# Eleven attention batches of 1,024 score columns instead of fourteen, and values of several batches in one stretch

### What does this kernel compute?

```python
h = rms_norm(x, mix_norm[l])
(a_q, a_ckv, a_iq, a_ik, a_iw, b_u, c_q, c_kv_cmp, c_kv_sel, c_kv_win, c_gate,
 merge_gate) = jnp.split(h @ w_in[l], offsets, axis=-1)
...
# A (DSA), per block of 128 queries, 8 heads of 64, one shared key and value head
score = einsum('bqhs,bqh->bqs', relu(logits), iwb)        # 4 indexer heads
score = where(key_pos <= t, score, NEG)
_, sel = lax.top_k(score, 64)
p = masked_softmax(einsum('bqhd,bqkd->bhqk', qb, k[sel]), sel <= t)
o = einsum('bhqk,bqkd->bqhd', p, v[sel])
...
# C (NSA), 8 heads over 2 groups of keys and values
p_c = masked_softmax(s_c, m_c) * any(m_c)                 # 15 compressed blocks
p_s = masked_softmax(s_s, tok <= t)                       # selected blocks
p_w = masked_softmax(s_w, m_w)                            # window
o = gate[0] * p_c @ v_c + gate[1] * p_s @ v_s + gate[2] * p_w @ v_w
...
g_a, g_b, g_c = split(sigmoid(merge_gate), 3)
merged = g_a * (y_a @ proj_a[l]) + g_b * (y_b @ proj_b[l]) + g_c * (y_c @ proj_c[l])
x = x + merged @ w_out[l]
```

### What was edited?

For the first 128 queries (`qt` 0) the two batches of four heads by 128 keys become one of eight heads by 128 keys, for the selected, window and DSA kinds. Every batch but the compressed ones then has 1,024 score columns, and there are 11 instead of 14, so the steps 9 to 11 have no new batch. The values come in four stretches (after the chunks of steps 2, 4, 7 and 10) instead of in eight. The last two DSA sums are kept in separate columns of the same PSUM tile, so both are split one after the other. The top-k rounds move: one into the opening after the first products of the GELU, and two into steps 5 and 6, where a compressed batch is masked or weighed.

```diff
@@ -83,21 +83,21 @@
 KC = K_BAND + len(WINDOWS) * BANDC
-def _nsa(qt):
-    return [("sel", qt, 0), ("sel", qt, 1), ("win", qt, 0), ("win", qt, 1), ("cmp", qt, 0)]
-
-
-BATCHES = _nsa(0) + _nsa(1) + [("dsa", qt, g) for qt in range(2) for g in range(2)]
+BATCHES = [
+    ("sel", 0, 0), ("win", 0, 0), ("cmp", 0, 0),
+    ("sel", 1, 0), ("sel", 1, 1), ("win", 1, 0), ("win", 1, 1), ("cmp", 1, 0),
+    ("dsa", 0, 0), ("dsa", 1, 0), ("dsa", 1, 1)]
 NB = len(BATCHES)
 STRIP, STRIPS = 32, 4
 CMP_W = 16
-VALUE_GROUPS = [(0, 1), (2, 3), (4,), (5, 6), (7, 8), (9,), (10, 11), (12, 13)]
-VALUES_AT = {1: 0, 3: 1, 4: 2, 6: 3, 8: 4, 9: 5, 11: 6}
+VALUE_GROUPS = [(0,), (1,), (2,), (3, 4), (5, 6), (7,), (8,), (9, 10)]
+VALUES_AT = {2: (0, 1, 2), 4: (3,), 7: (4, 5), 10: (6, 7)}
 GROUP_END = {("nsa", 0): 3, ("nsa", 1): 6, ("dsa", 0): 7, ("dsa", 1): 8}
 NG = len(VALUE_GROUPS)
-SLOT_FREE = {5: 1, 7: 2, 10: 4, 12: 5}
+SLOT = {0: 0, 1: 1, 3: 2, 4: 3, 5: 0, 6: 1, 8: 2, 9: 0, 10: 1}
+SLOT_FREE = {5: 1, 6: 2, 8: 4, 9: 5}
 LEAD = 2
 WARM_UP = 2
 KEEP_WARM = 8
...
@@ -110,7 +110,8 @@
 def heads_of(b):
-    return 8 if BATCHES[b][0] == "cmp" else 4
+    kind, qt, _ = BATCHES[b]
+    return 4 if kind != "cmp" and qt else 8
 TURN_BANK = {
...
@@ -120,13 +121,6 @@
 TURN_AT = {n: i for i, n in enumerate(TURNS)}
 TURN_NO = {n: sum(TURN_BANK[m] == TURN_BANK[n] for m in TURNS[: i + 1]) for i, n in enumerate(TURNS)}
 PER_BANK = [sum(b == k for b in TURN_BANK.values()) for k in range(4)]
-
-
-def slot_of(b):
-
-    kind, qt, g = BATCHES[b]
-    pair = next(n for n, group in enumerate(x for x in VALUE_GROUPS if len(x) == 2) if b in group)
-    return 2 * (pair % 2) + g
 def trunk(nc, x_in, pos_in, stream, small_in, w1_in, const_in, final_in, out):
...
@@ -784,7 +779,8 @@
                 def split_o(branch, tok, dst, ks):
                     act.wait_ge(values_done, l * NG + GROUP_END[branch, tok])
-                    act.activation(by_strips(dst, ks, tok), strip_sums, ACT.Copy).then_inc(t_hi_done, 1)
+                    col = P if (branch, tok) == ("dsa", 1) else 0
+                    act.activation(by_strips(dst, ks, tok), strip_sums(col), ACT.Copy).then_inc(t_hi_done, 1)
                 for f in range(3):
...
@@ -873,15 +869,15 @@
                                 f"qd{j}", qdT[:, 2 * j : 2 * j + 2, :].rearrange("p a t -> p (a t)"),
                                 turn_bank(f"qd{j}")[:, :],
                             )
-                    if k in (5, 10):
-                        split_o("nsa", k // 10, ychi, 0)
+                    if k in (3, 8):
+                        split_o("nsa", k // 8, ychi, 0)
                     if k + LEAD < NB:
                         exps(k + LEAD)
                 split(l, at, 25)
                 split_o("dsa", 0, xhi, 4)
+                split_o("dsa", 1, xhi, 4)
                 split(l, at, 26)
                 split(l, at, 27)
-                split_o("dsa", 1, xhi, 4)
                 split(l, at, 28)
                 split(l, at, 29)
                 split(l, at, 30)
...
@@ -1199,17 +1195,17 @@
                                 f, f, const[:, K_VALID + qt : K_VALID + qt + 1], gate, ALU.mult, ALU.mult))
                         else:
                             then(dve.tensor_tensor(f, f, gate, ALU.mult))
-                    own = cmp_probs if kind == "cmp" else probs[:, slot_of(b), :]
+                    own = cmp_probs if kind == "cmp" else probs[:, SLOT[b], :]
                     turned = cmp_probsT if kind == "cmp" else own
                     p = own[:, 0 : nh * w].rearrange("p (h k) -> p h k", k=w)[:, :, 0:n]
                     then(dve.tensor_tensor(p, p, f.unsqueeze(2).to_broadcast([P, nh, n]), ALU.mult))
                     dve.transpose(turned[:, 0 : nh * w], own[:, 0 : nh * w]).then_inc(turned_probs, 1)
-                def split_o(n_hi, tok, dst_hi, dst_lo, ks):
+                def split_o(n_hi, tok, dst_hi, dst_lo, ks, col=0):
                     dve.wait_ge(t_hi_done, l * 10 + n_hi)
                     dve.tensor_tensor(
-                        by_strips(dst_lo, ks, tok), strip_sums, by_strips(dst_hi, ks, tok).bitcast(F32), ALU.subtract
+                        by_strips(dst_lo, ks, tok), strip_sums(col), by_strips(dst_hi, ks, tok).bitcast(F32), ALU.subtract
                     ).then_inc(o_drained, 1)
                 def split_y(name, n_hi, dst_hi, dst_lo, ks):
...
@@ -1270,6 +1266,7 @@
                 then(dve.tensor_tensor(hid_t, hid_v, hid_v, ALU.mult))
                 then(dve.tensor_scalar(hid_t, hid_t, 0.044715, 1.0, ALU.mult, ALU.add))
                 dve.tensor_tensor(hid_t, hid_t, hid_v, ALU.mult).then_inc(gelu_inner, 1)
+                topk_round()
                 split(l, at, 11)
                 dve.wait_ge(gelu_tanh, l + 1)
                 dve.scalar_tensor_tensor(hid_t, hid_t, 1.0, hid_v, ALU.add, ALU.mult).then_inc(gelu_done, 1)
...
@@ -1283,7 +1280,6 @@
                 mark_drained(dve.tensor_tensor(
                     own_v, turn_bank("cmpo")[:, 64:192].rearrange("p (g d) -> p g d", g=2), own, ALU.mult), "cmpo")
                 mask_and_max(1)
-                topk_round()
                 for j in range(2):
                     dve.wait_ge(t_hi_done, l * 10 + j + 1)
                     for g in range(2):
...
@@ -1295,20 +1291,22 @@
                     mark_drained(ins, f"yb{j}")
                 for k in range(12):
                     c, tok = Z_CHUNKS + k // 2, k % 2
-                    weigh(k + 1)
-                    if k in (5, 10):
-                        split_o(3 + k // 10, k // 10, ychi, yclo, 0)
-                    if k == 8:
+                    if k + 1 < NB:
+                        weigh(k + 1)
+                    if k in (5, 6):
+                        topk_round()
+                    if k == 6:
                         selection_bias()
                     if k + LEAD < NB:
                         mask_and_max(k + LEAD)
                     split(l, at, 2 * c + 1 + tok)
-                    if k in (6, 7):
-                        topk_round()
+                    if k in (3, 8):
+                        split_o(3 + k // 8, k // 8, ychi, yclo, 0)
                 gated(0, 1, 0, 0)
-                split_o(5, 0, xhi, xlo, 4)
                 gated(0, 1, 0, 1)
-                weigh(13)
+
+                split_o(6, 0, xhi, xlo, 4)
+                split_o(6, 1, xhi, xlo, 4, P)
                 gated(0, 1, 1, 0)
                 split(l, at, 25)
                 gated(0, 1, 1, 1)
...
@@ -1652,9 +1649,10 @@
                         pe.wait_ge(nsa_v_in, (l + 1) * 16 * 16)
                     if n == 6:
                         pe.wait_ge(dsa_v_in, (l + 1) * 16 * 16)
-                    opens = {0: 0, 3: 1, 6: 2, 7: 3}
-                    if opens.get(n):
-                        pe.wait_ge(o_drained, l * 4 + opens[n])
+                    opens = (0, 3, 6, 7)
+                    if n in (3, 6):
+                        pe.wait_ge(o_drained, l * 4 + n // 3)
+                    col = P if n == 7 else 0
                     for kk in range(1 if kind == "cmp" else 4 * (qt + 1)):
                         for a in range(max(0, kk - 4 * qt), STRIPS):
                             rows = slice(STRIP * a, STRIP * (a + 1))
...
@@ -1668,12 +1666,15 @@
                                         "win": nsa_v[c][rows, kb, P + HD * grp : P + HD * (grp + 1)],
                                         "dsa": dsa_v[rows, kb, c, :],
                                     }[kind]
-                                    slot, w = slot_of(group[0]), P * (qt + 1)
-                                    p = probs[rows, slot : slot + 2, 0 : 4 * w].rearrange(
-                                        "p g (h e k) -> p g h e k", h=2, e=2)[:, :, :, grp, STRIP * kk : STRIP * (kk + 1)]
+                                    slot, keys = SLOT[group[0]], slice(STRIP * kk, STRIP * (kk + 1))
+                                    if qt:
+                                        p = probs[rows, slot : slot + 2, :].rearrange(
+                                            "p g (h e k) -> p g h e k", h=2, e=2)[:, :, :, grp, keys]
+                                    else:
+                                        p = probs[rows, slot, :].rearrange("p (h e k) -> p h e k", h=4, e=2)[:, :, grp, keys]
                                 ins = pe.matmul(
-                                    TO[grp * HD : (grp + 1) * HD, a, 0:P], v, p, start=n in opens and kk == 0, stop=True,
-                                    skip_group_check=True)
+                                    TO[grp * HD : (grp + 1) * HD, a, col : col + P], v, p, start=n in opens and kk == 0,
+                                    stop=True, skip_group_check=True)
                     ins.then_inc(values_done, 1)
                 def wait_roped(n):
...
@@ -1776,8 +1777,8 @@
                         wait_roped(8)
                         turn("qd0", pairs_of(C_QD, [0, 1]))
                         turn("qd1", pairs_of(C_QD, [2, 3]))
```

(13 more changed lines are left out.)

### Where does the old version spend its time?

The page is one execution under the profiler, slowest core; times in us unless marked ns, Lnnn a source line. Parts: engine busy times, 40 slices in busy tenths (PEclk is TensorE's granted clock), DMA queues, the critical chain, the costliest instruction groups (busy, mean ns, idle before and its releaser), DMA issues.

```text
span 1196.1 us, 18935 instructions
## 1 busy us (share of the span) xinstructions
PE 1178.8 (99%) x6442; PEld 966.0 (81%) x6442; DVE 979.5 (82%) x2136; ACT 618.5 (52%) x1044; POOL 72.1 (6%) x151
## 2 busy tenths in 40 slices
PE   8999999999999999999999999999999999999997
PEld 6888888887778888888888888888877788888886
DVE  7988887677889698888798898775778796988886
ACT  6544446646664464444464444465665635444443
POOL 5300000420000000000000000024000000000000
PEclk9999999999999999999999999999999999999999
DMA  9655553552435455555565655535444464655553
GB/s 375 228 200 180 181 210 141 208 187 83 176 140 183 172 196 204 178 209 179 207 223 199 210 178 208 198 147 191 144 151 142 141 212 141 226 197 205 202 181 144
DMA packets 37144, 223.53 MB, mean 187 GB/s; under 512 B 6753, under 2 KB 9441, under 8 KB 11233
## 3 DMA queue, kind: packets, MB, share of 16 engines
q1 hardware_dynamic: 35360, 216.36, 51.2%
q10 hardware_dynamic: 1696, 6.43, 1.5%
q0 software_dynamic: 32, 0.00, 0.0%
HBM read 218.58 MB, written 1.05 MB: 184 GB/s over the span
## 4 chain that ended last, share of the span: by engine, by line
PE 79%; DVE 13%; issue 5%; ACT 3%; DMA 0%; DVEq 0%; ACTq 0%
PE G L1407 19%; PE G L1409 19%; PE G L1408 19%; DVE wlo L956 5%; PE TO L1409 3%; PE TO L1407 3%; PE TO L1408 3%; PE SC L1407 3%; PE SC L1409 3%; PE SC L1408 3%; DVE sm L1178 2%; DVE probs L1205 2%; ACT whi L581 1%; PE TO L1423 1%; ACT probs L766 1%
## 5 line engine op out<-in xcount | busy, mean ns | idle before, releaser
L956 DVE TENSOR_TENSOR wlo<-raw,whi 128x1024 fp32r<-128x1024 f32 x396 | 469.2, 1227 | 99.4 <-ACT whi L581 97.5
L581 ACT ACTIVATE whi<-raw 128x1024 fp32r<-128x1024 f32 x396 | 397.3, 1053 | 254.7 <-PE G L1409 136.7
L1407 PE MATMUL G<-whi,xhi 128*128 128x512 f32 x1184 | 464.3, 392 | 5.6 <-DVE wlo L956 4.6
L1408 PE MATMUL G<-wlo,xhi 128*128 128x512 f32 x1184 | 457.6, 386 | 0.0
L1409 PE MATMUL G<-whi,xlo 128*128 128x512 f32 x1184 | 457.5, 386 | 0.0
L1407 PEld LDWEIGHTS G<-whi,xhi 128*128 128x128 f32 x1184 | 222.3, 188 | 59.3 <-DVE wlo L956 7.9
L1409 PEld LDWEIGHTS G<-whi,xlo 128*128 128x128 f32 x1184 | 222.4, 188 | 45.9
L1408 PEld LDWEIGHTS G<-wlo,xhi 128*128 128x128 f32 x1184 | 222.5, 188 | 42.8
L1044 DVE STREAM_TRANSPOSE shared_q<-shared_q 32x128 f32<-32x128 f32 x640 | 193.5, 302 | 8.3
L652 ACT ACTIVATE shared_q<-G,stat 128x256 f32<-128x256 f32 x88 | 41.9, 476 | 78.1 <-PE G L1409 75.6
L766 ACT ACTIVATE probs<-sm,stat 128x128 f32<-128x128 f32 (+1 forms) x96 | 42.6, 445 | 53.5 <-DVE stat L1184 53.5
(11 more groups left out here) (197 smaller groups left out, 983.2 us busy)
## 6 DMA issues: line engine op xcount, KB each, us to landing
raw<-stream SPq DMA_DIRECT2D x200, 1024.0 KB, 4.7
gates<-w_in ACTq DMA_DIRECT2D x2, 2048.0 KB, 9.3
z<-z SPq DMA_DIRECT2D x32, 64.0 KB, 4.4
x<-x_in SPq DMA_DIRECT2D x4, 256.0 KB, 5.9
raw<-stream SPq DMA_DIRECT2D x2, 512.0 KB, 5.2
small<-small_in ACTq DMA_DIRECT2D x2, 414.5 KB, 3.2
const<-const_in SPq DMA_DIRECT2D x1, 690.0 KB, 11.8
z<-zkv SPq DMA_DIRECT2D x32, 16.0 KB, 2.3
```

The source lines that it names most:

```text
L581: act.activation(whi[s][:, c], raw[s][:, c], ACT.Copy).then_inc(hi_done, 1)
L956: dve.tensor_tensor(wlo[s][:, c], raw[s][:, c], whi[s][:, c].bitcast(F32), ALU.subtract).then_inc(lo_done, 1)
L1407: pe.matmul(o, ahi, bhi, start=first, stop=False)
L1408: pe.matmul(o, ahi, blo, start=False, stop=False)
```

### How fast was the old version?

| | before |
|---|---|
| median of 3 runs | 1198.45 us (1197.74 to 1199.0) |
| the profiled execution's own time | 1197.88 us |
| its span | 1196.1 us |
| TensorE (PE) busy | 1178.8 us, 99% |
| VectorE (DVE) busy | 979.5 us, 82% |
| ScalarE (ACT) busy | 618.5 us, 52% |
| granted TensorE clock | 0.999 |
| chain that ended last | PE 79%, DVE 13%, issue 5%, ACT 3% |

### What was expected?

TensorE at full clock was taken to bound the attention, with some 10 us a layer empty behind the VectorE and ScalarE loop. Savings less longer exponentials gave 3 us a layer net, 6 in all: 1192 us, range 1184 to 1201.

### Did it help?

New time over old: 1.0017, so close to no change.

The changed kernel takes 1199.9 us (median of 20 runs, 1199.21 to 1202.10) where the kernel before takes 1198.55 us beside it: a ratio of 1.0017, with a 95% interval of 1.0011 to 1.0023. It is 1.35 us slower.

A forecast was written before the change was run, and what follows sets the result against it.

The forecast's parts named there:

- The empty time of TensorE: Attention, 260 to 360 us: weights 72 us, small matmuls some 19, so about 9 of 100 us empty; ceiling some 10 a layer.
- a shorter loop: Loop through VectorE and ScalarE (exponentials, weighing, next mask, low halves) hides TensorE's empty time; net gain 3 us a layer.
- That the gain lies on VectorE: No matmul taken away; three merged pairs of 128-key batches save about 1 us each, 3 us a layer.
- The cost of the opening: First two batches: exponentials 2.3 us and masks 1.5 us longer each, stalling TensorE for 2 to 3 us a layer.
- the strongest way to slower: Opening stalls TensorE while the loop behind stays as slow: 2 to 3 us a layer, 1203 us; slower given 0.18.
- The top-k round in the wait for the tanh: One round, 1.4 us, moves into the wait for the tanh, where VectorE was idle; counted as a gain.
- The exponentials of the tenth batch behind the values of the same step: Attention steps: the tenth batch's exponentials wait for values issued in the same step; a cost, no size given.

### Why was the prediction wrong?

The kernel was forecast at 1192 us, faster, and took 1199.9 us, 1.35 us slower than before. The main cause lies in the opening, the stretch ahead of the attention's twelve steps. The merged batches put eight exponentials where four stood, twice: first ahead of a high half of the weights, then ahead of the copies on ScalarE that make `ybhi` (the high half of branch B's output), for which VectorE waits 4.0 us. With the longer masks and weighings around them, the low half of the weights that TensorE needs at the start of step 2 starts 6.2 us later than before, and TensorE stands idle for 3.2 us a layer in steps 1 and 2, where it did not wait before; in the profiled execution its clock falls to half behind that wait in one layer. With the copies of `ybhi` put ahead of the second eight exponentials, and nothing else changed, that low half started 2.3 us earlier, TensorE's idle time was that of the kernel before again, and the kernel took 1195.25 us, faster than before.

- *The empty time of TensorE.* The prediction put it at 9 of the 100 us from 260 to 360 us, from 0.683 us a triple (the three weight matmuls of one tile), 20 ns a value matmul and 80 ns a score matmul. The waits of TensorE add up to 1.5 us there and 2.0 us in a layer's whole attention. The step that failed is this sum: the weights of that stretch took 75.4 us and not 72, and the small matmuls 23.2 and not 19. A group of 40 value matmuls took 1.06 us and not 0.80, eight score matmuls of 256 keys 1.06 and not 0.64, and 24 weight matmuls between two bursts of small ones 5.66 us and not 5.46 (24 times 0.2275). There were 2 us a layer to win from idleness, not 10, and the forecast of 3 us a layer from a shorter loop could not come. The kernel before shows these prices in TensorE's timeline (start us, us):

```profile
280.19 1.13 PE L1674 MATMUL TO<-probs,z 32*64 32x128 f32 x40
281.25 0.71 PE L1627 MATMUL SC<-kswT,shared_q 64*128 64x128 f32 x8
281.89 0.50 PE L1407 MATMUL G<-whi,xhi 128*128 128x512 f32 x1
282.23 0.40 PE L1408 MATMUL G<-wlo,xhi 128*128 128x512 f32 x1
...
287.55 1.07 PE L1627 MATMUL SC<-kcT,shared_q 64*128 64x15 f32 x16
```

- *That the gain lies on VectorE.* It was said that the change takes no matmul away, and the gain was sought in VectorE's savings. These came smaller than forecast (its busy time fell by 4.0 us in the run, 2.0 a layer and not 3), and TensorE hardly waited for VectorE. No matmul went, but bursts did: by the starts in the trace the values take 9.2 us in four stretches instead of 10.0 in eight, and the scores of 11 batches 11.6 us instead of 12.2. That is 1.4 us a layer, 2.8 a run. With the copies of `ybhi` ahead of the exponentials, where TensorE's idleness is back at 2.0 us a layer, the kernel took 2.9 us less than the kernel before beside it, which agrees. With the values spread over eight stretches again they took 10.0 us a layer, and the kernel 1204.03 us, 4 us more than the changed one; of the 3.1 us between the two profiled executions (1205.2 and 1202.1 us) the values are 1.6, and a second fall of the clock is most of the rest. The Trainium skill, "TensorEngine Tiling (Array Packing)", Key Properties, says that a change of the tiling mode drains TensorE. The dearer first weight matmul after a burst (0.34 us to the next, not 0.23) fits that; no run here measures the drain by itself.

- *The cost of the opening.* The longer exponentials and masks of the first two batches were named, as the strongest way to slower, with 2 to 3 us a layer. That came: TensorE's idleness grew by 2.1 and 2.2 us in the two layers. It was given the smaller chance. The forecast set the exponentials against the weighing that waits for them; that `ybhi`, and behind it the low halves, stand after them in ScalarE's own order is in none of its terms. Their price was also too high: eight with their sums took 3.1 us and not 4.6, since the read of a sum overlaps the next exponential (they start 0.39 us apart, where one exponential is 389 ns and one read 187), and the mask of a merged batch took 0.8 us more and not 1.5. 1203 us did not come, because the fewer bursts gave back 2.8 us.

- *The top-k round in the wait for the tanh.* As said, it cost nothing there: the low half behind it starts at 254.44 us where it started at 253.36, and the run was 1.0 us late already. But its old place was the wait for `ybhi`, which it had filled; with it gone and the exponentials twice as many, VectorE idled there for 4.0 us instead of 1.2. It was counted as a gain of 1.4 us; the place it left became the wait.

- *The exponentials of the tenth batch behind the values of the same step.* Named as a cost; VectorE weighs that batch at 340.75 us without a wait, and no wait of TensorE comes of it.

The sum of the parts closes on the attention stretch of each layer, from its first score matmul to the first matmul of the turns behind the gates. It took 133.1 us in both layers before, and 135.5 and 133.8 us with the change: 2.1 us more idleness, 1.6 for the fall of the clock and 1.4 less from fewer bursts in the first layer; 2.2 more and 1.4 less, without a fall, in the second. With the copies of `ybhi` ahead of the exponentials it took 131.6 us in both. Of the medians the sum explains the sign and the size, and not each tenth: two layers without a fall would be some 1.5 us slower, while the eleven quicker of the 20 executions have a median of 1199.6 us, 1.05 more than before, and the nine slower ones 1201.3.

### What carries over to other kernels?

Before pricing a change by an engine's empty time, read that engine's waits in the stretch; a budget from the price of one instruction misses what each change of kind costs, and here that turned 1.5 us of 100 into 9. When a batch is made larger, look at what stands behind it in each engine's own order, above all ahead of a loop, where nothing else fills the wait: a copy whose inputs have long been ready belongs ahead of the long instruction. With a ring whose low halves are needed at fixed steps, it matters in which step the extra work stands. In the variant with the merged window batch taken apart again, two top-k rounds in steps 6 and 7 and the bias in step 7 left TensorE idle for 1.78 us in step 8 (1199.36 us); with the rounds in steps 4 and 6 and the bias in step 6 that was 0.40 us (1195.26 us).

### What did the runs show of the hardware?

TensorE's clock fell to half after an idle time of 2.13 us in one layer of the changed kernel and held after 2.17 us in the other layer of the same execution. With the merged window batch taken apart again it fell after 1.78 us in the first layer and 1.79 in the second; with the copies of `ybhi` put ahead of the exponentials it held after 1.02 us. A fall cost 1.6 us. With the window batch apart the ten runs stand in three levels, 1197.25 to 1197.52 us (mean granted clock 0.998 to 0.999), 1199.28 to 1199.71 (0.997) and 1200.96 to 1201.10 (0.995): about 2 us lie between one level and the next, and the profiled execution, of the highest level, has one fall in each layer.
